# Value products of the first attention taken two at a time, at the odd steps of a head

### What does this kernel compute?

```python
def latent_dense_attention(q, k, v, k_ctx, v_ctx, scale):
    ...
    s = jnp.concatenate([einsum('bqhd,bchd->bhqc', qi, k_ctx),
                         einsum('bqhd,bkhd->bhqk', qi, k)], axis=-1) * scale
    p = jax.nn.softmax(s, axis=-1)
    return (einsum('bhqc,bchd->bqhd', p[..., :n_ctx], v_ctx)
            + einsum('bhqk,bkhd->bqhd', p[..., n_ctx:], v))

q_ctx = mla_queries(h_ctx, cq_g, w_uq, q_g)          # rmsnorm(rmsnorm(cq) @ w_uq)
o_ctx = attend_grouped(q_ctx, k_ctx, v_ctx, scale)
```

### What was edited?

The value products of steps 0 and 1 follow each other between the two slots of step 1, those of steps 2 and 3 in step 3, and so on to 8 and 9 in step 9. Steps 0, 2, 4, 6 and 8 have none. Step 10 keeps its own. All products, their order among themselves, the waits and the buffers stay as they are.

```diff
@@ def head(h, b, use, prep, before), TensorE
                             if u == 0 and before:
                                 spread(h - 1, 1 - b)
                             for v in (2 * u, 2 * u + 1):
-                                if v % 2:
+                                if v % 2 and u % 2:
+                                    pv(h, b, u - 1)
+                                if v % 2 and (u % 2 or u == NU - 1):
                                     pv(h, b, u)
                                 for one in steps_at(v) if prep else []:
                                     step(*one, h + 1, 1 - b, use)
```

### What does the profiler show before the change?

How to read it: one execution, slowest core, us unless ns; L and a number is a source line. 1 busy time by engine, 2 the same in 40 slices (tenths; PEclk the granted TensorE clock), 3 DMA queues, 4 the chain that set the end, 5 groups by cost and what they waited for, 6 DMA issues and landing times. The chain is left out here.

```text
span 3048.9 us, 38038 instructions
## 1 busy us (share of the span) xinstructions
PE 2911.8 (96%) x13994; PEld 2106.6 (69%) x13994; DVE 1811.4 (59%) x2476; ACT 1349.0 (44%) x2138; POOL 702.6 (23%) x509
## 2 busy tenths in 40 slices
PE   5998999999999999999999999969999999999999
PEld 2563444444478888889998887834548788888887
DVE  5124655556536888888863444346653878887442
ACT  4014565655624444446652432136662544445231
POOL 0002555555610233330000000034550133331000
PEclk9998999999999999999999999979999999999999
DMA  9920000000030222225664431032211122224453
GB/s 380 375 93 2 5 3 4 4 2 2 7 117 29 83 83 83 83 83 175 189 206 126 143 102 49 35 73 65 59 46 48 64 83 83 83 83 148 137 171 100
DMA packets 101750, 282.86 MB, mean 93 GB/s; under 512 B 12129, under 2 KB 27745, under 8 KB 94562
## 3 DMA queue, kind: packets, MB, share of 16 engines
q1 hardware_dynamic: 101602, 280.88, 28.4%
HBM read 237.97 MB, written 27.26 MB: 87 GB/s over the span
## 5 line engine op out<-in xcount | busy, mean ns | idle before, releaser
L1370 ACT ACTIVATE z_wh<-part 128x512 fp32r<-128x512 f32 x266 | 166.3, 629 | 337.1 <-PE PS L1241 194.3
L1746 DVE TENSOR_TENSOR z_wdl<-part,z_wdh 128x512 fp32r<-128x512 f32 (+3 forms) x208 | 148.8, 721 | 256.5 <-ACT z_wdh L1423 256.3
L1241 PE MATMUL PS<-s_uh,z_wl 128*128 128x512 f32 x736 | 286.6, 389 | 0.0
L1240 PE MATMUL PS<-s_ul,z_wh 128*128 128x512 f32 x736 | 286.5, 389 | 0.0
L1239 PE MATMUL PS<-s_uh,z_wh 128*128 128x512 f32 x736 | 286.4, 389 | 0.0
L1423 ACT ACTIVATE z_wdh<-part 128x512 fp32r<-128x512 f32 (+3 forms) x208 | 135.3, 655 | 303.1 <-DMA part<-in_w_down 302.0
L2403 POOL TENSOR_TENSOR X<-X 128x1024 f32<-128x1024 f32 x96 | 229.3, 2388 | 63.1 <-ACT X L2629 62.2
L1667 DVE TENSOR_TENSOR z_wl<-part,z_wh 128x512 fp32r<-128x512 f32 x266 | 218.4, 833 | 34.4 <-ACT z_wh L1370 34.4
L1226 POOL TENSOR_TENSOR part<-part,part 128x512 f32<-128x512 f32 x38 | 56.5, 1487 | 775.1 <-DMA part<-in_w_up 775.1
L2629 ACT ACTIVATE X<-PS 128x512 f32<-128x512 f32 x252 | 145.0, 593 | 143.0 <-PE PS L2425 135.6
L2725 DVE TENSOR_REDUCE part<-PS 128x1 f32<-128x512 f32 (+1 forms) x312 | 161.8, 579 | 17.1 <-PE PS L2528 16.3
(11 more groups left out here) (410 smaller groups left out, 7565.9 us busy)
## 6 DMA issues: line engine op xcount, KB each, us to landing
part<-in_w_up SPq DMA_DIRECT2D x132, 512.0 KB, 3.6
part<-in_mod_w SPq DMA_DIRECT2D x48, 1024.0 KB, 7.4
part<-in_w_down SPq DMA_DIRECT2D x96, 256.0 KB, 2.7
gated<-part SPq DMA_DIRECT2D x44, 512.0 KB, 2.6
part<-gated SPq DMA_DIRECT2D x87, 256.0 KB, 5.2
part<-in_w_down SPq DMA_DIRECT2D x32, 384.0 KB, 3.1
part<-in_w_down SPq DMA_DIRECT2D x32, 320.0 KB, 3.2
part<-in_w_down SPq DMA_DIRECT2D x48, 192.0 KB, 2.4
```

The costliest lines, as they stand in the source:

```text
L1240: pe.matmul(bank_, w_h, x_l, start=False, stop=False, skip_group_check=further)
L1241: return pe.matmul(bank_, w_l, x_h, start=False, stop=stop, skip_group_check=further)
L1370: act.activation(wh[i][:, :], full[b][i], ACT.Copy).then_inc(s["hi"], 1)
L1746: dve.tensor_tensor(wdl[j][:, :width(e)], wd[j][:, :width(e)], wdh[j][:, :width(e)].bitcast(F32), ALU.subtract).then_inc(s["wdl"], 1)
```

### How fast was the old version?

| what | value |
|---|---|
| median of 3 runs | 3051.41 us |
| the profiled execution's own time | 3050.67 us |
| span of its profile | 3048.9 us |
| granted TensorE clock, mean | 0.982 |
| TensorE busy, share of the span | 96% |
| VectorE, ScalarE, GpSimd busy | 59%, 44%, 23% |
| first attention (300 to 843 us): TensorE busy | 516.28 of 543 us |
| the same: VectorE, ScalarE, GpSimd busy | 311.76, 334.56, 299.47 us |
| the same: granted clock | 0.99 |

### Faster or slower?

The kernel now needs 1.4% more time.

The changed kernel took 3091.21 us (3088.06 to 3095.84, 4 runs) against 3049.59 us of the kernel before (4 runs): a ratio of 1.0137, 95% interval 1.0119 to 1.0156, 41.6 us slower. The forecast was 3075, with 3062 to 3086.

The account below looks back on a forecast made before the run. TensorE, busy for 516 of 543 us, was taken to bound the first attention. About 2.7 us per head less 0.3 gave +2.4 in 11 heads, 26, less some 1 in the last head: +25, so 3075 us, 3062 to 3086.

Parts of the forecast that it names:

- The even steps get no shorter: Steps 6 and 8 of the first attention: without their value product, VectorE's reductions still pace them, ending at about 2.2 us.
- The odd steps get longer by a product, less what two in a row save: Steps 7 and 9: longer by one value product less the drain, 1.01 - 0.15 = 0.86 us, so 0.9 each with the even step.
- The product of step 4 is paid behind the wait in step 5: Step 4's value product filled time ahead of step 5's 1.20 us wait; without it the wait grows and 0.86 us is paid.
- The wait on the reductions: TensorE's total wait on VectorE's row-maximum reductions, 15.9 us before, should about double or more.
- The sum without the clock: Per-head total in the first attention: about 2.7 us longer, less about 0.3 at step 3, so +2.4 us in 11 heads.
- The forecast's 45 us per head: Length of one head of the first attention, taken as some 45 us.
- The gain at step 3: Step 3's second value product hides part of TensorE's 0.48 us wait for the rotated queries, worth about 0.3 us per head.

### Why the direction was right and the size wrong

**The main cause, in two parts.** In the preparation of the next head, VectorE reduces row maxima out of three banks, and TensorE can only go on as they are freed. The value products of the even steps had stood exactly there. With them gone TensorE waits, and then it does the same products later, where there is no wait for them to fill. That makes 2.60 us per head: it is what remained when filler kept the clock up (49.98 us for a full head against 47.38 us for one of the kernel before without low clock). The rest is TensorE's clock: behind the waits of step 5 it fell to the lower level, a granted clock of 0.50 (a low stretch), in all 11 heads instead of 2, and the value products behind it took 2.98 us instead of 1.94. Six throwaway products placed in the longer of these waits (1.75 us) brought the clock back in all 11 and took 1.33 us off each head, from 51.24 to 49.90 us in the mean. The kernel before already paid 1.65 us in each of its two such heads, 0.30 us per head in the mean, so the change adds 1.03. So 11 x (2.60 + 1.03) = 40 us, less 1 us saved in the last head, stands against 41.6 us measured (3091.21 us, where 3075 was forecast).

**The even steps get no shorter: right.** The forecast was that the second group of three products would be paced by reductions of 0.545 us each, so that a step without its value product still takes about 2.2 us from the first group to the next scores. It took 2.19, against 2.15 with the product. Steps 6 and 8 changed by -0.01 and +0.05 us.

**The odd steps get longer by a product, less what two in a row save: right.** Forecast 0.86 to 0.9 us; steps 7 and 9 grew by 0.86 and 0.81. A single product occupies TensorE for 1.01 us, from its start to the next operation's; a pair took 1.86 us in the changed kernel, 500.73 to 502.59:

```profile
500.73 1.94 PE L2455 MATMUL PS<-X,part 128*64 128x512 f32 x8
502.59 0.50 PE L2423 MATMUL PS<-h_qh,h_kh 128*128 128x512 f32 x1
```

The Trainium skill, "TensorEngine Tiling (Array Packing)", section "Key Properties", says that changing the tiling mode drains TensorE; the trace fits that, since two products in a row cost 1.86 us and not twice 1.01, but no run separates the drain from other causes. The saving of 0.16 us per pair is real, whatever makes it, and small beside the waits.

**The product of step 4 is paid behind the wait in step 5: right.** Forecast 0.86 us. With the clock held up by filler, steps 4 and 5 together took 1.35 us more than in heads of before without low clock; 0.5 of it is the lead of steps 2 and 3, lost there (see below), which leaves 0.85. With the low clock this pair costs more than any other: moving step 4's product alone took the kernel to 3078.79 us against 3054.13, +24.7 us, where the pairs 6/7 and 8/9 together cost 28.0. Step 4 shrank by 1.11 us and step 5 grew by 3.38. But giving step 4 its product back in the changed kernel still left +28.4 us, since 9 of 11 heads kept a low stretch.

**The step that failed: no term for the clock behind the wait.** The forecast charged 2.4 us per head and let every product run at the speed it had before. It saw that the wait of 1.20 us on the first maximum would grow, and took that for idle time alone. The wait on the reductions grew as forecast, to double or more: from 15.9 to 35.7 us in all. The sum without the clock was near, 2.4 against 2.60 measured. What failed is that it had no term for the granted clock, worth 1.33 us in each of 11 heads, 15 us in all, or 11 us more than before. The forecast's 45 us per head is 543 us over 12 heads; a full head takes 47.4, but no term of the sum used it.

The kernel before already showed the price: its two heads with a low stretch took 49.07 and 48.99 us, and its other full heads 47.4. The windows view of the kernel before, a low stretch in one head and the same place, 4.21 us into step 5, in another head (the granted clock is the third number from the end):

```profile
464.70:468.10 3.40, 3.40 (x10) 1.13 (x10) 2.10 (x5) 0.00 (x0) 1.69 (x1) 0.51 0.00 0
561.14:564.54 3.40, 3.40 (x17) 1.66 (x16) 2.90 (x7) 0.87 (x2) 1.68 (x1) 1.00 0.00 0
```

So the price, 1.6 us a head, was there to be read. How many heads would pay it was not: that remained a guess between 2 and 11.

**The gain at step 3: there, and lost again.** The forecast took 0.3 us off each head, because the second value product hides part of the wait for the rotated queries. It does (4.8 to 2.9 us in all), and steps 2 and 3 together became 0.5 us shorter. But that lead only reaches the wait of step 5 sooner, which this term left out. With all pairs except 4/5, the two heads without low clock took 49.13 us; with the pairs 6/7 and 8/9 alone the three full heads of that kind took 49.17 to 49.20. The early pairs gave nothing. Without this term the forecast's sum is 2.7 us per head, against 2.60.

**What stays open.** With the pairs 6/7 and 8/9 alone, the wait in step 5 was 1.22 us, as long as before, and still 7 of 11 heads fell to the lower clock. So the filler shows that the low clock needs the idle time, but its length does not settle it alone. The low stretches of neighbouring heads start 51.20 us apart in that kernel, whose heads with one take 50.7 us, and after three such heads one has none; in the changed kernel the heads settle at 51.20 us and none is spared. Perhaps the place of the wait in time counts. This was not isolated.

### What carries over to other kernels?

Independent work that stands between two groups waiting for the same few buffers is filler: moving it elsewhere leaves the step as long as it was and makes another one longer. When a change lengthens a wait of TensorE, look whether the trace of before already has heads or tiles with a low granted clock behind that wait; the difference in length between those and the others is a term of the sum, here about half as large as all the rest (1.33 against 2.60 us per head). How many will be hit does not follow from the length of the wait alone, so give the range both ends. Saving 0.16 us per pair does not pay for either.

### What did the runs show of the hardware?

Adding work made the kernel faster: 66 unused products (six in each of 11 heads) in idle times of 1.75 us took 14.6 us off the attention, and the kernel went from 41.6 to 22.7 us above the one before. Waits as short as 1.2 us in front of dense products were followed by the lower clock in 2 heads of 11 in one kernel and in 7 in another, waits of 1.48 us in 9, and waits of 1.75 us behind one of 0.4 or 0.67 in all 11. A low stretch of the usual length cost 1.3 to 1.7 us.
